# Feed-forward of six of eight tile pairs by one level of Strassen's scheme, with a ring of eight small weight pieces

## The chip, the cores and the metric

One Trainium2 chip, all 8 cores, each with the same program on its own two batch rows (16 rows in all) and its own copies of the weights. The time is device microseconds of the slowest core. Engines are named as in the profile: PE (TensorE matmul), PEld (its weight load), DVE (VectorE), ACT (ScalarE), POOL (GpSimd), SP (SyncE, which here only issues DMAs). Each engine works through its own queue in order; a step that waits holds back all that is queued behind it on that engine.

## The reference

Two decoder layers over x (16 x 2048 x 2048, float32), with per-row shift, scale and gate vectors computed from a condition c:

```
for l in range(2):
    sh_m, sc_m, g_m, sh_f, sc_f, g_f = split(silu(c) @ w_mod[l] + b_mod[l], 6)
    h = x * (1 + sc_m) + sh_m
    a, val, gate, z = split(h @ w_in[l])            # 512, 768, 768, 1536 columns
    y = concat(pool_mixer(a), conv_module(val, gate), sgu(z)) @ w_out[l]
    x = layer_norm(ALPHA * x + g_m * y)
    h = x * (1 + sc_f) + sh_f
    f = square(relu(h @ w_ff1[l])) @ w_ff2[l]       # 2048 -> 8192 -> 2048
    x = layer_norm(ALPHA * x + g_f * f)
```

## The kernel before

Channels lie on the 128 partitions, tokens along the free dimension. A tile is 512 tokens of one batch row with 16 channel chunks. A pair is two tiles, b = 0 and 1, one from each of the core's two rows. There are 8 pairs: n = 0 to 3 are layer 0 and 4 to 7 are layer 1. `make_plan` writes a list of steps, and each engine's program walks this list and takes the steps that concern it, so the order of the list is the order of every queue. Within a pair the list is cut into ticks. One tick is one group of 16 matmuls into one PSUM bank. Four stages follow each other:

- **in** (68 ticks): gate and val for six chunks c (4 ticks each, two tiles), with the conv steps between them; then `a`, `zv` (128x256 matmuls) and `zu`. Val products go to DRAM and back (`hs`), and so do conv results (`cs`); SP issues these DMAs in list order. Ticks 0 to 24 also carry the LayerNorm of the pair before on DVE and ACT (`Bg(ln_ff...)`), ticks 30 to 52 the loading of x.
- **out** (32 ticks): the output projection. In pair 0 the two tiles alternate on one weight unit, in the others tile 0 runs through first (`b` outside, `oc` inside).
- **ff1, ff2**: first half of the hidden layer (ff1 for j < 32), first half of ff2, second half of both. One tick of ff2 has 32 matmuls. `hstream` prepares the next pair's h beside the last ff2.

Weights come in units of 1 MB (128 x 4096 bf16: two column chunks of 16 blocks, or half a column of ff2). `Plan.steps` gives each unit a slot of a ring of `NSLOT = 3`, as soon as one is free. `mod` steps (32 matmuls of 2 columns on a unit of `w_mod`), the conv weights and the constants go through the same ring. A unit of kind cast is read as float32 by POOL's DMA queue and turned to bf16 on the way; if it is stored as well, SP writes it to a bf16 copy (`wb`), and later fetches are plain loads by SP.

```
spots = [s for s in range(NSLOT) if s not in live.values()]
if not spots:
    return
late = {"w": g < U_F1, "z": g < 3, "c": g < NCV, "m": False, "k": False}[kind]
how = "load" if kind == "k" else "cast" if kind == "m" or cnt <= late else "load"
...
bgs.append(Bg([lambda u=u: precast("w", U_GV + u) for u in range(6)], 198, 258))
mu = {1: range(48, 72), 2: range(72, 96)} if npair > 2 else {1: range(48, 96)}
if n in mu:
    bgs.append(Bg(mods(mu[n]), 118, 258))
```

So the first two fetches of a unit of layer 0's in and out stages are casts (the first only, for other units), layer 1's are cast and stored ahead of time in pair 3, and the 48 mod steps of layer 1 run beside the feed-forward of pairs 1 and 2.

Lines that the text names: L631 gate, val, a, zu; L646 conv; L683 zv; L707 out; L717 ff1; L727 ff2; L611 mod; L655 and L658 the sums of the convolution's LayerNorm; L665 and L667 those of the big LayerNorms. ff1 is evicted by ACT (L870, square) and DVE (L1065), ff2 and out by DVE (L1045, added to x), whose sums for the LayerNorm are built by ACT (L863, square) and POOL (L1163, L1168). L1051, L1057 and L817 apply the LayerNorm, L744 makes h, L935 is val on DVE, L1084 and L1077 issue the loads and casts.

## Time and profile before

| | |
|---|---|
| Runs shown | 10792.02 us median of 3 (10780.16 to 12075.75) |
| The profiled execution | 10792.16 us, span of the slowest core 10790.9 us |
| Cores | 10727.8 to 10790.9 us, granted TensorE clock 0.967 to 0.973 of full |
| PE busy | 10017.8 us (93%), 51336 matmuls |
| DVE, ACT, POOL busy | 28%, 24%, 14% |
| DMA | 1515.18 MB, mean 140 GB/s |

Busy PE does not mean PE at its peak; what a stage is worth is read from the waits inside it. A share of the DMA engines is the mean over the 16 engines of the core.

### The profile page before, as it was taken

Reading aid. Unit: us, or ns where it says so; the run is one execution under the profiler, and the core shown is the slowest. Engines: PE = TensorE matmul, PEld = TensorE weight load, DVE = VectorE, ACT = ScalarE, POOL = GpSimd, SP = SyncE. Lnnn points to the kernel's source line nnn. Section 1 sums busy time; section 2 is a strip of 40 time slices with the busy share of each in tenths; the row PEclk is TensorE's granted clock in tenths of the full one; section 3 lists DMA queues with packets and bytes.
Section 4 is the critical chain, followed back from the end, with each engine's and each line's share of the span. In section 5 each row is a group of like instructions: output and inputs, shape, how many; then the busy total and the mean of one; then the engine's idle time right before and its main releaser. Section 6 shows DMA issues by size and latency. Waiting matters only on the chain.

```text
span 10790.9 us, 133181 instructions; the slowest of 8 cores (10727.8 to 10790.9 us)
## 1 busy us (share of the span) xinstructions
PE 10017.8 (93%) x51336; PEld 4766.6 (44%) x51336; DVE 2967.9 (28%) x4255; ACT 2626.3 (24%) x3726; POOL 1533.5 (14%) x1521
## 2 busy tenths in 40 slices
PE   4779996999989999899998999989999899989998
PEld 2434443444444444444444444444445444444443
DVE  1331114411154112431124311342114411154112
ACT  1330123401144012430124301252013510144011
POOL 1120030300202002020021101220011200202002
PEclk9889998999999999999999999989999999999999
DMA  9687878544354443556544777733226322353224
GB/s 170 114 154 177 188 180 210 154 128 117 117 168 132 124 120 115 166 171 177 167 135 153 170 159 159 196 131 109 75 99 180 120 91 76 109 167 121 91 78 148
DMA packets 587390, 1515.18 MB, mean 140 GB/s; under 512 B 326928, under 2 KB 339472, under 8 KB 463888
## 3 DMA queue, kind: packets, MB, share of 16 engines
q1 hardware_dynamic: 488880, 1111.85, 31.0%
q0 software_dynamic: 88672, 327.70, 18.9%
q10 hardware_dynamic: 9216, 67.11, 1.6%
q8 instruction: 418, 6.85, 0.3%
q14 instruction: 204, 1.67, 0.1%
HBM read 1545.86 MB, written 288.36 MB: 170 GB/s over the span
## 4 chain that ended last, share of the span: by engine, by line
PE 79%; DMA 7%; DVE 5%; ACT 4%; issue 3%; SPq 1%; POOL 0%; DVEq 0%; ACTq 0%; POOLq 0%
PE ps L727 33%; PE ps L717 29%; PE ps L707 7%; PE ps L631 6%; DMA arena<-wmod 2%; DMA arena<-wsl 2%; PE ps L683 2%; ACT arena L807 1%; DMA arena<-wcvb 1%; DVE arena L1051 1%; DVE arena L1057 1%; DVE arena L935 1%; DMA arena<-hs 1%; PE ps L646 1%; ACT arena L817 1%
## 5 line engine op out<-in xcount | busy, mean ns | idle before, releaser
L717 PE MATMUL ps<-arena 128*128 128x512 bf16 x16384 | 3589.8, 382 | 89.5 <-ACT arena L744 53.1
L727 PE MATMUL ps<-arena 128*128 128x512 bf16 x16384 | 3540.9, 379 | 0.0
L717 PEld LDWEIGHTS ps<-arena 128*128 128x128 bf16 x16384 | 1606.7, 98 | 2051.9 <-issue 157.4
L727 PEld LDWEIGHTS ps<-arena 128*128 128x128 bf16 x16384 | 1602.1, 98 | 1930.6 <-issue 0.6
L870 ACT ACTIVATE arena<-ps 128x512 f32<-128x512 f32 x1024 | 608.8, 595 | 4416.3 <-PE ps L717 4413.9
L1045 DVE SCALAR_TENSOR_TENSOR arena<-ps,arena 128x512 f32<-128x512 f32 x768 | 575.4, 750 | 3614.7 <-PE ps L727 3122.5
L1065 DVE SCALAR_TENSOR_TENSOR arena<-ps,arena 128x512 bf16<-128x512 f32 x1024 | 707.3, 692 | 2776.9 <-ACT arena L870 2657.1
L631 PE MATMUL ps<-arena 128*128 128x512 bf16 x5632 | 1306.6, 390 | 54.8 <-DMA arena<-wb 37.0
L1163 POOL TENSOR_TENSOR arena<-arena 128x512 f32<-128x512 f32 x480 | 609.9, 1271 | 3742.0 <-DVE arena L1045 3741.0
L707 PE MATMUL ps<-arena 128*128 128x512 bf16 x4096 | 906.2, 383 | 48.2 <-DMA arena<-wsl 15.5
L631 PEld LDWEIGHTS ps<-arena 128*128 128x128 bf16 x5632 | 556.7, 100 | 733.6 <-issue 168.3
L863 ACT ACTIVATE arena<-arena 128x512 f32<-128x512 f32 x480 | 300.8, 628 | 1588.7 <-DVE arena L1045 1562.0
L707 PEld LDWEIGHTS ps<-arena 128*128 128x128 bf16 x4096 | 401.8, 99 | 543.5 <-issue 78.9
L1168 POOL TENSOR_TENSOR arena<-arena 128x512 f32<-128x512 f32 x480 | 607.3, 1265 | 65.2 <-ACT arena L863 65.2
L817 ACT ACTIVATE arena<-arena 128x512 f32<-128x512 f32 x512 | 414.9, 811 | 720.9 <-DVE arena L1057 716.5
L744 ACT ACTIVATE arena<-arena 128x512 bf16<-128x512 f32 x512 | 408.7, 804 | 324.0 <-DMA arena<-xp 127.2
L1077 POOL DMA_DIRECT2D arena<-wsl x185 | 133.2, 720 | 1999.9 <-PE ps L717 786.7
L683 PE MATMUL ps<-arena 128*128 128x256 bf16 x3072 | 382.0, 286 | 22.7 <-ACT arena L834 16.6
L1057 DVE TENSOR_TENSOR arena<-ps,arena 128x512 f32<-128x512 f32 x512 | 354.3, 692 | 54.5 <-DVE arena L1051 1.4
L1051 DVE SCALAR_TENSOR_TENSOR arena<-ps,arena 128x512 f32<-128x512 f32 x512 | 360.4, 704 | 0.0
L683 PEld LDWEIGHTS ps<-arena 128*128 128x128 bf16 x3072 | 313.2, 102 | 90.7 <-issue 29.9
L1077 POOL DMA_DIRECT2D arena<-wmod x96 | 69.1, 720 | 1533.2 <-PE ps L611 715.6
(80 smaller groups left out, 2937.7 us busy)
## 6 DMA issues: line engine op xcount, KB each, us to landing
arena<-wb SPq DMA_DIRECT2D x640, 1024.0 KB, 5.3
arena<-wsl POOLq DMA_DIRECT2D x185, 1024.0 KB, 11.4
wb<-arena SPq DMA_DIRECT2D x166, 1024.0 KB, 4.9
arena<-wmod POOLq DMA_DIRECT2D x96, 1024.0 KB, 9.3
arena<-wcvb SPq DMA_DIRECT2D x72, 640.0 KB, 5.9
arena<-x SPq DMA_DIRECT2D x32, 1024.0 KB, 14.7
xp<-arena ACTq DMA_DIRECT2D x32, 1024.0 KB, 7.6
arena<-xp SPq DMA_DIRECT2D x128, 256.0 KB, 3.2
```

Source lines behind the costliest of these rows:

```text
L631: m = e.matmul(ps, lhsT=wv[:, kc * 128:kc * 128 + 128], rhs=hT[b][:, kc, :], start=(kc == 0), stop=(kc == KC - 1))
L683: m = e.matmul(ps[:, 0:256], lhsT=hT[b][:, kc, tb * 128:(tb + 1) * 128], rhs=wv[:, kc * 256:(kc + 1) * 256], start=(kc == 0), stop=(kc == ...
L707: m = e.matmul(ps, lhsT=wv[:, kc * 128:kc * 128 + 128], rhs=yT[b][:, kc, :], start=(kc == 0), stop=(kc == KC - 1))
L717: m = e.matmul(ps, lhsT=wv[:, kc * 128:kc * 128 + 128], rhs=hT[b][:, kc, :], start=(kc == 0), stop=(kc == KC - 1))
L727: m = e.matmul(ps, lhsT=wv[:, j * 128:j * 128 + 128], rhs=h1T[b][:, j, :], start=(j == 0), stop=(j == 31))
L817: e.activation(out=xT[b][:, kc, :], in_=xT[b][:, kc, :], func=AF.Identity, scale=ppv(gn, l, kc), bias=ppv(bn, l, kc)).then_inc(*ev.up(act_ ...
L870: e.activation(out=ft[f][:, 0:T], in_=banks[bank[0]], func=AF.Square).then_inc(*ev.up(act_done, 1, ("f_sq", n, b, j)))
L1045: e.scalar_tensor_tensor(out=xT[b][:, oc, :], in0=banks[bank[0]], scalar=dsc(gm, l, oc, b), in1=xT[b][:, oc, :], op0=ALU.mult, op1=ALU.add ...
L1051: e.scalar_tensor_tensor(out=xT[b][:, kc, :], in0=banks[SUMB], scalar=-1.0 / D, in1=xT[b][:, kc, :], op0=ALU.mult, op1=ALU.add).then_inc(* ...
L1065: e.scalar_tensor_tensor(out=h1T[b][:, j % 32, :], in0=banks[bank[0]], scalar=0.0, in1=ft[f][:, 0:T], op0=ALU.is_gt, op1=ALU.mult).then_in ...
L1163: e.tensor_tensor(out=acc[b], in0=xT[b][:, 0, :] if oc == 1 else acc[b], in1=xT[b][:, oc, :], op=ALU.add).then_inc(*ev.up(pool_done, 1, (" ...
L1168: e.tensor_tensor(out=acq[b], in0=acq[b], in1=sq[sqt[0]], op=ALU.add).then_inc(*ev.up(pool_done, 1, ("acq", n, sub, b, oc)))
```

## The change

**Feed-forward.** In pairs 1, 2, 3, 5, 6 and 7 the two tiles are the rows of a 2x2 block matrix, and a weight matrix is cut in two halves along its input and two along its output. A block is one chunk of 128 outputs of each half. Before, it took 4 x 16 matmuls; now it takes 7 products of 8 matmuls (`prod`, L888), in the order 2, 5, 1, 4, 3, 7, 6, directly one behind the other. The products are built in three banks: product 4 adds onto 2 and 7 onto 4, 3 adds onto 5 and 6 onto 3, so a product waits for the eviction of what lies below it. The hidden layer runs in four passes q of 2048; ff1 of pass 0 stays plain, ff1 of passes 1 to 3 (type 1 blocks, 24 in a pair) and all of ff2 (type 2, 32 in a pair) are Strassen blocks. A type 2 block ends in six DVE additions onto x (`xt`, L1292, and `e2`, L1318), and in the last pass each of its four results also takes the LayerNorm sums. DVE builds the sums of activations (`hcomb`, `hcomb2`, `fcomb`, bf16, 128x512).

**Weight sums.** Pairs 0 and 4 stay plain, in the same four passes. Their 56 feed-forward units per layer are each cast once (kind `f`), DVE builds five sums of 128x1024 from each (`prep`), and SP writes seven pieces per unit to DRAM (`ws`, 1.75 MB). The Strassen pairs load pieces of 256 KB, one per product.

**Ring.** The ring has `NPIECE = 8` pieces of 256 KB. A 1 MB unit takes four pieces at 0 or 4, so the ring holds two units where it held three. Conv weights have buffers of their own, over the scratch of the LayerNorm sums: one buffer for conv steps 0 to 4, two from step 5 on. The constants are loaded and computed in every pair.

**Order.** Layer 1's 48 mod steps move from the feed-forward of pairs 1 and 2 to the in stages of pairs 1, 2 and 3 (16 each, ticks 4 to 66). Nothing is cast ahead for pair 1 or for layer 1: layer 1's units are cast in pair 4 and cast and stored in pair 5. The LayerNorm of both tiles of the last pair comes after the last matmul.

```
-SLOT = 8192
-NSLOT = 3
+PIECE = 2048
+NPIECE = 8
...
+                kind, g, keep = self.units[issued]
+                size = 1 if kind == "s" else 4
+                busy = {p for i in live for p in self.place[i]}
+                spots = [p for p in range(0, NPIECE, size) if not busy & set(range(p, p + size))]
...
+                how, store = "load", False
+                if kind in ("m", "f"):
+                    how = "cast"
+                elif kind in ("w", "z"):
+                    late = kind == "z" or g % NU < U_F1
+                    how = "cast" if cnt <= late else "load"
+                    store = how == "cast" and cnt == late
...
+        def prep(su, unit):
+            P.add("prep", l, su, unit, su % 2, P.turn(("st", su % 2), ("sstored", l, su)))
...
+        class Block:
...
+            def product(self, m):
+                if m == 2:
+                    self.b = P.bank()
+                    self.c = P.bank()
+                    self.a = P.bank()
...
+                bank = self.a if m == 1 else self.b if m in (2, 4, 7) else self.c
+                P.add("prod", m, self.key, unit, bank)
+                if m == 2:
+                    P.add("e_sb", self.key, self.b, self.t, self.twas)
+                elif m == 5:
+                    P.add("e_g", self.key, self.c, self.t)
+                elif m == 1:
+                    P.add("e_t", self.key, self.a, self.t)
...
+        def chain(blocks):
+
+            order = [(blk, m) for blk in blocks for m in (2, 5, 1, 4, 3, 7, 6)]
...
+            for q in range(NPASS):
+                last = len(ticks)
+                chain([Block(2, q, i) for i in range(8)]
+                      + [Block(1, q + 1, i) for i in range(8) if q + 1 < NPASS])
...
-            bgs.append(Bg([lambda u=u: precast("w", U_GV + u) for u in range(6)], 198, 258))
-        if l == 0 and n > 0:
-            mu = {1: range(48, 72), 2: range(72, 96)} if npair > 2 else {1: range(48, 96)}
-            if n in mu:
-                bgs.append(Bg(mods(mu[n]), 118, 258))
...
+        elif l == 0:
+            a, z = 48 + 48 * (p - 1) // (npair - 1), 48 + 48 * p // (npair - 1)
+            bgs.append(Bg(mods(range(a, z)), 4, 66))
+        at(10, lambda: P.add("consts", l, n, P.bank(), P.bank()))
...
-    for f in ln_ff(NP_ - 1, 1):
-        f()
+    for b in range(2) if plain_ff(NP_ - 1) else range(2):
+        for f in ln_ff(NP_ - 1, b):
+            f()
...
+                    if m in (1, 2, 5):
+                        ps = take(bank)
+                    else:
+                        ps = banks[bank[0]]
+                        if m == 4:
+                            pe.wait_ge(("sb", *key))
+                        elif m == 3:
+                            pe.wait_ge(("g", *key))
+                        else:
+                            pe.wait_ge(("read", "21" if m == 7 else "12", *key))
+                    pe.wait_ge(("unit", i))
```

**PE, start of the in stage of pair 2, before.** L665 and L667 are the LayerNorm sums of the pair before, L646 is conv.

```order
324 L727 MATMUL ps<-arena 128x512 x1024
325 L631 MATMUL ps<-arena 128x512 x16
326 L665 MATMUL ps<-arena 128x512
327 L667 MATMUL ps<-arena 128x512
328 L631 MATMUL ps<-arena 128x512 x128
329 L646 MATMUL ps<-arena 128x128 x20
330 L631 MATMUL ps<-arena 128x512 x32
331 L646 MATMUL ps<-arena 128x128 x20
332 L631 MATMUL ps<-arena 128x512 x32
333 L646 MATMUL ps<-arena 128x128 x20
```

**The same place of PE with the change.** L759 is gate and val (was L631), L740 is mod (was L611), L774 is conv (was L646), L749 the constants.

```order
309 L759 MATMUL ps<-arena 128x512 x64
310 L740 MATMUL ps<-arena 128x2 x32
311 L759 MATMUL ps<-arena 128x512 x48
312 L740 MATMUL ps<-arena 128x2 x32
313 L759 MATMUL ps<-arena 128x512 x16
314 L774 MATMUL ps<-arena 128x128 x20
315 L759 MATMUL ps<-arena 128x512 x32
316 L774 MATMUL ps<-arena 128x128 x20
317 L749 MATMUL ps<-arena 128x512
318 L749 MATMUL ps<-arena 128x256
```

A mod step now stands about every fourth group, right behind the last group that uses a gate and val unit.

**SP, the same stage with the change.** L1548 and L1555 write and read `hs`, L1565 writes `cs`, L1371 loads a 1 MB unit of the ring, L1390 loads conv weights.

```order
293 L1555 DMA arena<-hs 128x8x64 x2
294 L1390 DMA arena<-wcvb 128x2560
295 L1548 DMA hs<-arena 128x8x64 x2
296 L1371 DMA arena<-wb 128x4096
297 L1555 DMA arena<-hs 128x8x64
298 L1565 DMA cs<-arena 128x512
```

The gate and val unit for chunk c + 1 (row 296) is issued behind the `hs` writes of the last val groups of chunk c.

**DVE, two type 2 blocks of pair 1 with the change.** L1277 is `e_g`, L1284 `e_t`, L1292 the two `xt`, L1318 the four `e2`.

```order
1084 L1277 TENSOR_TENSOR arena<-ps,arena 128x512
1085 L1284 TENSOR_TENSOR arena<-ps,arena 128x512
1086 L1292 SCALAR_TENSOR_TENSOR arena<-arena 128x512 x2
1087 L1318 SCALAR_TENSOR_TENSOR arena<-ps,arena 128x512 x4
1088 L1277 TENSOR_TENSOR arena<-ps,arena 128x512
1089 L1284 TENSOR_TENSOR arena<-ps,arena 128x512
1090 L1292 SCALAR_TENSOR_TENSOR arena<-arena 128x512 x2
1091 L1318 SCALAR_TENSOR_TENSOR arena<-ps,arena 128x512 x4
```

Before, DVE had one L1045 per 32 matmuls of ff2 there; now it has eight operations per block of 56 matmuls.

## Rows read from the trace of the kernel before

**Rows 1.** The page: its head and PE's line of part 1.

```profile
span 10790.9 us, 133181 instructions; the slowest of 8 cores (10727.8 to 10790.9 us)
PE 10017.8 (93%) x51336; PEld 4766.6 (44%) x51336; DVE 2967.9 (28%) x4255; ACT 2626.3 (24%) x3726; POOL 1533.5 (14%) x1521
```

**Rows 2.** The chain that ended last, one whole ff2 stage: start, duration, what.

```profile
1379.98 221.01 PE ps L727 x1024
```

**Rows 3.** Waits of PE over the span: total us, times, longest.

```profile
PE ps L611 <- DMA arena<-wmod: 153.1, 26, 18.0
PE ps L658 <- ACT arena L790: 132.7, 9, 16.9
```

**Rows 4.** Busy time by window: last three columns granted clock, DMA share, GB/s.

```profile
7520.00:7730.00 210.00, 210.00 (x974) 95.22 (x973) 22.55 (x31) 0.00 (x0) 0.00 (x0) 1.00 0.22 80
6230.00:6440.00 210.00, 210.00 (x975) 95.20 (x973) 23.25 (x31) 0.00 (x0) 10.71 (x15) 1.00 0.78 160
9250.00:9460.00 210.00, 210.00 (x975) 95.21 (x974) 23.27 (x31) 42.08 (x63) 71.00 (x57) 1.00 0.34 114
5590.00:5700.00 110.00, 100.68 (x565) 50.70 (x564) 81.75 (x88) 40.16 (x52) 0.13 (x2) 0.95 0.72 202
1700.00:1800.00 100.00, 63.55 (x361) 33.67 (x362) 39.20 (x54) 15.46 (x23) 15.29 (x28) 0.80 0.97 215
1600.80:1938.70 337.90, 240.00 (x1414) 133.50 (x1413) 151.23 (x209) 123.88 (x166) 32.20 (x53) 0.85 0.79 190
5586.00:5865.30 279.30, 231.12 (x1414) 131.26 (x1413) 153.34 (x225) 123.79 (x166) 13.02 (x30) 0.91 0.55 165
```

**Rows 5.** The page, parts 3 and 6: a DMA queue's share, and median us to landing.

```profile
q0 software_dynamic: 88672, 327.70, 18.9%
arena<-wb SPq DMA_DIRECT2D x640, 1024.0 KB, 5.3
arena<-wmod POOLq DMA_DIRECT2D x96, 1024.0 KB, 9.3
arena<-wcvb SPq DMA_DIRECT2D x72, 640.0 KB, 5.9
```

**Rows 6.** Groups by form: busy us, mean ns of one, then idle before.

```profile
L870 ACT ACTIVATE arena<-ps 128x512 f32<-128x512 f32 x1024 | 608.8, 595 | 4416.3 <-PE ps L717 4413.9 <-DVE arena L1065 2.4
L1045 DVE SCALAR_TENSOR_TENSOR arena<-ps,arena 128x512 f32<-128x512 f32 x768 | 575.4, 750 | 3614.7 <-PE ps L727 3122.5 <-PE ps L707 492.2
L1057 DVE TENSOR_TENSOR arena<-ps,arena 128x512 f32<-128x512 f32 x512 | 354.3, 692 | 54.5 <-DVE arena L1051 1.4
L1029 DVE TENSOR_TENSOR arena<-arena 128x512 bf16<-128x512 f32 x96 | 66.5, 693 | 50.0 <-ACT arena L849 34.7 <-DVE arena L1022 10.4 <-ACT arena L790 2.8
L1163 POOL TENSOR_TENSOR arena<-arena 128x512 f32<-128x512 f32 x480 | 609.9, 1271 | 3742.0 <-DVE arena L1045 3741.0
```

**Rows 7.** Timeline: two handovers, PE to ACT and DVE to PE.

```profile
10756.85 1.10 PE L667 MATMUL ps<-arena 128*128 128x512 f32 x2
10758.05 0.60 ACT L797 ACTIVATE arena<-ps 128x512 f32<-128x512 f32 x1 [3.19 <-PE ps L667]
...
481.03 0.69 DVE L1029 TENSOR_TENSOR arena<-arena 128x512 bf16<-128x512 f32 x1 [0.17 <-DVE arena L1022]
481.87 0.38 PE L707 MATMUL ps<-arena 128*128 128x512 bf16 x1 [1.95 <-DVE arena L1029]
```

**Rows 8.** Timeline of DVE and SP in pair 2's in stage: a val, the next load.

```profile
3005.31 2.45 DVE L935 TENSOR_TENSOR arena<-ps,arena 128x512 bf16<-128x512 f32 x1
3008.36 1.12 SPq L1084 DMA_DIRECT2D arena<-wcvb  x1
```

**Rows 9.** Timeline of PE: a group before an idle, one behind it, and zv groups.

```profile
8300.01 3.61 PE L631 MATMUL ps<-arena 128*128 128x512 bf16 x16
8307.74 6.54 PE L631 MATMUL ps<-arena 128*128 128x512 bf16 x16 [4.12 <-DMA arena<-wb]
...
366.79 10.64 PE L683 MATMUL ps<-arena 128*128 128x256 bf16 x96
```

More of the change, by code:

```diff
@@ L121, in steps @@
     def steps(self):
-        out, live, last, issued = [], {}, {}, 0
-        freed, at, fetched = {}, {}, {}
+        out, live, last = [], {}, {}
+        freed, fetched, stored = {}, {}, set()
+        self.place = {}
+        issued = 0
         def fill():
@@ L243, in pair @@
         first = p == 0
+        plain = plain_ff(n)
         ticks, att, bgs = [], {}, []
@@ L323, in ff2 @@
[L323 to L329 removed]
+            if names:
+                P.done(unit, ("ff1_pe", n, q, b, j), *names[1:])
+            P.add("ff1", n, q, b, j, half, unit, P.bank(), f, P.turn(("ft", f), ("f", n, q, b, j)))
@@ new lines, in ff1_plain, with tick @@
+        def ff1_plain(q):
+            def tick(i, b, half, begin, end):
+                g = l * NU + U_F1 + q * 8 + i
+                kind = "w" if q == 0 else "f"
+                unit = held("ff", kind, g, begin)
+                su = (q - 1) * 8 + i
+                ff1(b, q, i, half, unit, end and ((0,) if q == 0 else (0, ("astored", l, su), ("prep", l, su))))
+                if begin and q > 0:
+                    prep(su, unit)
+                if q == 0 and not plain and b == 1 and half == 1:
+                    P.add("fcomb", n, q, i)
+            if q == 0:
+                for b in range(2):
+                    for i in range(8):
+                        for half in range(2):
+                            ticks.append(lambda i=i, b=b, half=half: tick(i, b, half, half == 0, half == 1))
+            else:
+                for i in range(8):
+                    for k in range(4):
+                        ticks.append(lambda i=i, k=k: tick(i, k // 2, k % 2, k == 0, k == 3))
@@ new lines, in ff2_plain, with tick @@
+        def ff2_plain(q):
+            def tick(i, k):
+                b, half = k % 2, k // 2
+                g = l * NU + U_F2 + q * 8 + i
+                su = 24 + q * 8 + i
+                unit = held("ff", "f", g, k == 0)
+                ff2(b, q, i, half, unit, (0, ("astored", l, su), ("prep", l, su)) if k == 3 else None)
+                if k == 0:
+                    prep(su, unit)
+            for i in range(8):
+                for k in range(4):
+                    ticks.append(lambda i=i, k=k: tick(i, k))
```

673 lines of the change are left out of this document (452 added, 221 removed).

## The prediction, made before the changed kernel was run

> **What bounds the kernel now.** I read the page first: PE is busy 93% of a span of 10790.9 us [rows 1]. Then the chain that ended last: a whole ff2 stage stands in it as one piece, 1024 matmuls in 221.01 us [rows 2], so 0.2158 us per matmul with no wait inside. A group of 16 takes 3.45 us, a product of 8 takes 1.73. The waits of PE [rows 3] name no feed-forward line among their largest: they are the casts of w_mod (153.1 us, nearly all ahead of pair 0's first group) and the LayerNorm of the convolution (132.7 us, 16.5 per in stage). The windows [rows 4] then separate the stages. Feed-forward windows have granted clock 1.00 and a DMA share of 0.22 with plain loads and 0.78 with cast and store. In stages run at 0.85 to 0.91 clock, with DMA shares of 0.79 (pair 1, 337.9 us) and 0.55 (pair 4, 279.3 us). So feed-forward is bound by the matmul count, and fewer matmuls come off the end in full if nothing new waits. The in stages are where a thinner supply of weights shows at once.
>
> **What the change takes away.** A Strassen pair has 56 blocks of 56 matmuls where 64 stood: 448 fewer, 2688 in six pairs. At 0.2158 us [rows 2] that is -580 us. Everything else in the change costs.
>
> **Blocks of seven products.** A result is read about 0.3 us after its last matmul's slot (PE's modelled end to ACT is 0.10 us [rows 7], and the modelled end lies 0.17 behind the slot), and PE follows a DVE end by 0.15 us [rows 7]. Count from the start of a type 2 block. Product 1 ends at 5.2, `e_t` runs 5.5 to 6.2 (0.69 [rows 6]), the two `xt` have the size of L1029 (0.69, and DVE starts independent operations closer than that) and end near 7.5, then the addition for 21 (0.75 [rows 6]) ends at 8.25 and lets product 7 start at 8.4. Its turn is 8.6. So it fits, with 0.2 us to spare. Type 1 frees that bank by one ACT relu of 0.6 us [rows 6] and has more. Passes 0 to 2: no stall.
> In the last pass each result also passes POOL, two additions of 1.27 us [rows 6], and ACT's square of the next result waits for a scratch buffer until POOL is done; `e_sb` of the next block is queued behind that and comes near 5.4 to 6.2 instead of 2.6, while product 4 wants it at 5.2. That costs 0.6 to 1.4 us in each of 48 blocks: 29 to 67 us, I take 45.
> The sums of activations are all-bf16 tensor_tensor, which no row shows. Priced like L1029 (0.69, mixed types [rows 6]) the last `fcomb` of a pass ends 0.95 us after its first user wants it; 18 passes make 17 us. Below: an operation on half the bytes may be quicker, 0 us. I take 17.
> The Trainium skill (VectorE: DVE Perf Modes, section "Mode 2×_1P") says that such an operation gives two results per cycle when all tensors are 16-bit; then this term would be 0 and the sum 17 us lower.
>
> **Loads of pieces.** A product wants 256 KB per 1.73 us, 152 GB/s. A window with 30 h loads of 256 KB beside the plain ones has DMA share 0.34 at 114 GB/s against 0.22 at 80 [rows 4]: near 300 GB/s at full share. So the stream needs about half of it, eight pieces ahead, and 0.8 in the last pass with the h loads. Hidden; 0 us.
>
> **The plain pairs' feed-forward.** The queue of casts took 18.9% of the span for 327.70 MB [rows 5]: 6.5 us of all 16 engines per 1 MB unit. A plain load takes 0.22 of 13.8 us [rows 4], 3.0. A `f` unit now costs 6.5 + 1.75 x 3.0 = 11.8 us of DMA in its 13.8 us of matmuls (share 0.85; cast and store have 0.78 now). With two units in the ring the next cast starts when the last unit ends and has 13.8 us; it needs 9.3 [rows 5] plus 0.4 for issue, and the large store starts only about 8 us in, when `prep` is done. It fits; 10 us for entries and a slow landing or two.
>
> **The ring of two large units.** This is the large cost. Before, the third slot let the next unit load while a mod unit and the present one held two.
> Pairs 2 and 3: from tick 8 of the in stage on, the mod unit is used at the same tick at which the gate and val unit ends, so the next weight unit gets its place only when it is wanted. SP has it queued behind the last val (DVE 2.45 us, SP's next load 0.6 us after it [rows 8]), so it is issued 3.4 us late and lands in 5.3 [rows 5] to some 7 with a cast beside it; less 0.8 us of mod matmuls that is 9 us, five times: 45. Twice after `a`, without val: 6 each, 12. First mod, cast 9.3 us [rows 5] with one group to hide it: 6. In the zv part (1.8 us a group [rows 9]) five casts and four loads have two to four groups ahead of them: 26. Together 89. Clock: a group behind an idle of 4.12 us took 6.54 us where 3.61 is usual [rows 9]; ten idles at 2.5 us: 25. Less what these stalls hide, half of the LayerNorm waits that stand there now (16.5 us for one of the two [rows 3]) and the waits for conv weights: -25. So 89 per pair, 178.
> Pair 1: its in stage has 0.79 x 337.9 = 267 us of DMA [rows 4]. Six gate and val units are now cast and stored (+6.5 each) and 16 mod casts come in: 410 us. At the highest share that a window shows, 0.97 [rows 4], that is 423, at 0.93 it is 441: +94. The out stage starts with one unit ahead fewer: +12. Sum 106.
> Pair 5: 0.55 x 279.3 = 154 us of DMA [rows 4], plus 14 units (6.5 each) and 12 conv units (4.1 each) cast and stored instead of loaded: 294 us. The first 110 us are at 0.72 already [rows 4], so it is crowded there; at a mean share of 0.84 the stage takes 350: +70.
> Pair 4: casts only, +25 in the in stage (first 110 us: 79 + 47 us of DMA); out with tile 0 first gives a unit 6.9 us, while cast and use of one slot take 16.6 per two units, +11, and cast and store 9.8 per unit, +23; ff1 the same for eight units, of which before paid most, +5; clock +10. Sum 74.
> Pair 0: casts and 48 mods through two slots: in +40 (four units of 8 to 9 us that are wanted at once, the others 1 to 3), out +18, ff1 and the eight mods in it +55. Sum 113.
> Pairs 6 and 7: conv steps 0 to 4 share one buffer; a load of 5.9 us [rows 5] against 6.9 between them: +10 in all.
>
> **Small terms.** Constants in six more pairs at 1.7 us of float32 matmuls (two of 512 columns take 1.10 [rows 7]): +10. The LayerNorm of tile 0 of pair 7 was hidden beside the last ff2; now it stands in front of tile 1's. From the sums of tile 1 to the end it is 10790.9 - 10756.9 = 34 us now [rows 1, 7]: +33.
>
> **Sum.** -580 + 45 + 17 + 10 + 178 + 106 + 70 + 74 + 113 + 10 + 10 + 33 = +86 us. The profiled execution took 10792.16 us, as the median of the runs (10792.02), so 10,880 us, 0.8% slower. That is inside 2% (10,576 to 11,008), about what a measurement of this kernel can tell from no change.
>
> **Rivals.**
> 1. *The ring hides more than I count.* If stalls are only what the DMA's own work forces (about 150 us in pairs 1, 4 and 5) and the mod casts land in time, 10792 - 580 + 105 (blocks, constants, tail) + 150 = 10,470 us. For it: PE waits overlap other waits. Against it: in the order the load stands behind the step that frees its slot, and half of the ring is occupied until then. 14%.
> 2. *The last `f` cast doesn't land.* Slower: the deciding point is a landing of 13.4 us after issue. The share of 0.85 is close to full and all eight cores do it at once. A shortfall of 3 us in each of 112 units is 336 us: 11,216 us. Against: 0.78 was carried without any idle. 10%.
> 3. *The seven products stall on their evictions.* It decides when `e2` for 21 ends later than 8.45 us into the block; I have 8.25. 1 us per block in 336 blocks: 11,216 us. Against: type 1 has more room. 10%.
> 4. *The clock falls in the chain.* With the clock at its lower level (1.2 GHz) for a tenth of 18816 x 0.2158 = 4060 us, +406 us: 11,290 us. Against: six zv groups of 1.77 us each, every one in a new bank, ran at full rate [rows 9]. 4%.
> The Trainium skill (TensorE: Matmul & The Clock Gate, section "A second HAM failure mode: psum-queue depth-cycling") describes a kernel that lost throughput by changing PSUM banks every iteration; that is rival 4, and the zv row speaks against it here.
> 5. *Fewer matmuls aren't there.* The order has 18816 matmuls of L888 in six runs of 3136; this has no chance worth a number.
>
> **How the numbers follow.** 62% for my case, with 10,880 as its centre; 10,620 if the ring costs 60% of what I count, 11,050 to 11,170 if it costs 130% and the last pass its upper bound. Rival 1 keeps 14%, rivals 2 and 3 10% each, rival 4 4%. The range 10,600 to 11,200 us leaves out rival 1 and rival 4 and the ends of 2 and 3. Faster by over 2%: rival 1 and a little of mine, 0.16. Slower by over 2%: rivals 2 to 4 and the upper end of mine, 0.27. Within: 0.57.
>
> **What the profile after would show.** Feed-forward of pairs 2 and 3 at 3648 matmuls in about 795 us with idle only in its last pass; L888 at 0.216 us. In stages of pairs 2 and 3 at 365 us with PE idle ended by wb and wmod, clock near 0.8. Pair 1's in stage near 430 to 450 us, DMA share over 0.9. No PE idle in `f` stages. The tail after the last matmul near 72 us. I'm wrong if PE waits on ACT or DVE stand in passes 0 to 2, if `f` casts take over 13 us, or if the in stages of pairs 2 and 3 grow by less than 50 us.

## The result, and the profile after

The changed kernel takes 11,077 us (11,076.66 and 11,082.8) against 10,780 to 10,792: ratio 1.0272, 95% interval 1.0228 to 1.0316, 2.7% slower. The forecast was 10,880 us, 0.8% slower. Other executions, of every kernel here, take some per cent longer because the cores of one die run at a lower granted clock; they are left out on all sides, and where such a die stands in a profile (e1, e9, e11), a core of the other die is read. The profiled execution took 11,076.66 us, 284.5 more than that of before, where the sum said 86.

The page after, its head, PE's line and the queue of casts; they answer to [rows 1] and [rows 5]:

```profile
span 11075.5 us, 141993 instructions; the slowest of 8 cores (11045.2 to 11075.5 us)
...
PE 9618.1 (87%) x48672; PEld 4536.9 (41%) x48672; DVE 4677.3 (42%) x7331; ACT 3173.6 (29%) x4638; POOL 1573.5 (14%) x1573
...
q0 software_dynamic: 97920, 358.64, 19.5%
```

PE has 400 us less work and stands still 684 us more. The matmuls are gone: 2664 fewer, which is the 2688 of the sum less 24 for the constants. That PE's busy time fell by 400 us and not by 580 comes in part from the same waits, since a group of matmuls behind an idle takes longer (below): PE's busy time in pair 2's in stage rose from 230 to 265 us, and only 13 us of that are mod steps. The question is where the waiting is. The waits of PE over the span, which answer to [rows 3] (total us, times, longest):

```profile
PE ps L740 <- DMA arena<-wmod: 254.8, 47, 18.3
PE ps L759 <- DMA arena<-wb: 175.3, 18, 18.4
PE ps L759 <- DMA arena<-wsl: 162.7, 19, 22.1
PE ps L786 <- ACT arena L956: 133.1, 8, 16.9
```

wmod (before: 153.1) and the weights of gate and val (L759) lead. No line of the seven products is among them. The windows of pair 1's, pair 2's and pair 4's in stages, of the five plain stages of pair 0 from its second ff1 on, and of pair 1's chain of products say the same; they answer to [rows 4] (window, length, busy PE, PEld, DVE, ACT, POOL, granted clock, DMA share, GB/s):

```profile
1783.80:2270.30 486.50, 281.40 (x1929) 155.46 (x1928) 155.50 (x231) 124.22 (x166) 51.10 (x79) 0.77 0.83 183
3215.20:3627.20 412.00, 265.09 (x1929) 149.92 (x1928) 154.56 (x231) 124.45 (x167) 33.23 (x53) 0.81 0.61 155
...
5889.10:6219.10 330.00, 258.93 (x1416) 140.31 (x1416) 154.79 (x230) 123.52 (x166) 36.13 (x60) 0.81 0.66 139
...
1104.50:1657.10 552.60, 552.60 (x2562) 250.52 (x2561) 231.04 (x360) 56.72 (x95) 28.67 (x40) 1.00 0.78 210
...
2531.80:3215.20 683.40, 679.19 (x3137) 304.17 (x3136) 298.35 (x493) 191.05 (x312) 67.65 (x55) 1.00 0.59 164
```

The chain runs at clock 1.00 with 4.2 us of idle in 683.4; these five plain stages have none at all. Pair 2's in stage has 147 us of idle at a DMA share of only 0.61: it waits for transfers while the DMA engines are far from full.

Lengths of stages in us, read off PE's timeline (first matmul of a stage to first matmul of the next), on the slowest core of each profile. Feed-forward is all from ff1 to the next pair.

| | before | after | difference | forecast |
|---|---|---|---|---|
| pair 0: in, out, feed-forward | 331, 179, 946 | 388, 224, 1026 | +57, +45, +80 | +40, +18, +55 |
| pair 1: in, out | 338, 124 | 486, 140 | +149, +15 | +94, +12 |
| pair 2: in | 277 | 412 | +135 | +89 |
| pair 3: in | 281 | 418 | +137 | +89 |
| pair 4: in, out, feed-forward | 279, 114, 906 | 330, 162, 941 | +51, +48, +35 | +25, +34, +15 |
| pair 5: in | 289 | 366 | +77 | +70 |
| pairs 6 and 7: in | 276, 280 | 280, 277 | +4, -3 | +5, +5 |
| feed-forward of pairs 1, 2, 3, 5, 6, 7 | 912, 912, 912, 893, 893, 895 | 805, 806, 809, 807, 807, 804 | -107, -107, -103, -86, -86, -91 | 795 in pairs 2 and 3 |
| last matmul of ff2 or a product to the end | 38 | 71 | +33 | +33 |

The differences add up to 283 us.

**One period of pair 2's in stage.** PE's waits in that stage are led by the weight units:

```profile
PE ps L759 <- DMA arena<-wb: 84.4, 9, 18.2
```

PE's timeline (start, duration, what, idle before it and what ended it) has the last gate and val group of a unit, a mod step, and the first group of the next unit:

```profile
3282.02 3.62 PE L759 MATMUL ps<-arena 128*128 128x512 bf16 x16
3285.47 0.94 PE L740 MATMUL ps<-arena 128*128 128x2 bf16 x32
3302.70 6.04 PE L759 MATMUL ps<-arena 128*128 128x512 bf16 x16 [16.29 <-DMA arena<-wb]
```

The same stretch on DVE, POOL and SP. L1336 and L1342 are the LayerNorm of pair 1, L1128 is val on DVE, L1367 issues the next mod cast, L1371 loads the unit that PE waits for:

```profile
3285.77 0.68 DVE L1336 SCALAR_TENSOR_TENSOR arena<-ps,arena 128x512 f32<-128x512 f32 x1
...
3286.55 0.69 DVE L1342 TENSOR_TENSOR arena<-ps,arena 128x512 f32<-128x512 f32 x1
3286.97 0.72 POOL L1367 DMA_DIRECT2D arena<-wmod  x1 [24.37 <-PE ps L740]
3287.16 2.43 DVE L1128 TENSOR_TENSOR arena<-ps,arena 128x512 bf16<-128x512 f32 x1
...
3289.72 0.37 SPq L1548 DMA_DIRECT2D hs<-arena  x1
3290.19 0.63 SPq L1371 DMA_DIRECT2D arena<-wb  x1
3290.92 2.46 SPq L1555 DMA_DIRECT2D arena<-hs  x1
```

And the issues of that stretch, with KB and us from issue to landing:

```profile
arena<-wmod POOLq DMA_DIRECT2D x1, 1024.0 KB, 9.8
...
arena<-wb SPq DMA_DIRECT2D x1, 1024.0 KB, 12.4
```

PE could use the next unit at 3286.4. Its load is issued 3.8 us later, since SP has it behind the write of the last val and DVE works on the LayerNorm ahead of that val. The sum had 3.4, so that part was right. But it is under way 12.4 us, beside and behind a mod cast issued 3.2 us before it; the sum had given it 5.3 to 7. Of the four periods from here on the idles are 16.29, 15.43, 15.41 and 18.22 us, where the sum had 9.

### The profile page after: what moved, and what is told of

Its sections match the earlier page's. It is cut to its first block, busy times and chain, and to the rows that moved or that the text cites. A ratio compares the mean times of both kernels' runs of the same rounds, so it can differ in the third digit from the quotient of the medians.

```text
span 11075.5 us, 141993 instructions; the slowest of 8 cores (11045.2 to 11075.5 us)
## 1 busy us (share of the span) xinstructions
PE 9618.1 (87%) x48672; PEld 4536.9 (41%) x48672; DVE 4677.3 (42%) x7331; ACT 3173.6 (29%) x4638; POOL 1573.5 (14%) x1573
## 3 DMA queue, kind: packets, MB, share of 16 engines
q0 software_dynamic: 97920, 358.64, 19.5%
## 4 chain that ended last, share of the span: by engine, by line
PE 70%; DMA 15%; DVE 4%; ACT 4%; issue 3%; SPq 2%; POOL 1%; DVEq 0%; ACTq 0%; POOLq 0%
PE ps L888 35%; PE ps L845 12%; PE ps L835 6%; PE ps L855 6%; PE ps L759 6%; DMA arena<-wsl 5%; DMA arena<-wmod 3%; DMA arena<-wb 2%; PE ps L811 2%; DMA arena<-hs 1%; SPq L1571 1%; ACT arena L973 1%; DMA arena<-wcv 1%; DMA arena<-wz 1%; DVE arena L1336 1%
## 5 line engine op out<-in xcount | busy, mean ns | idle before, releaser
L888 PE MATMUL ps<-arena 128*128 128x512 bf16 x18816 | 4076.9, 379 | 23.6 <-ACT arena L1042 13.6
L888 PEld LDWEIGHTS ps<-arena 128*128 128x128 bf16 x18816 | 1824.6, 98 | 2275.0 <-issue 108.0
L845 PE MATMUL ps<-arena 128*128 128x512 bf16 x7168 | 1600.9, 386 | 108.4 <-ACT arena L905 71.6
L759 PE MATMUL ps<-arena 128*128 128x512 bf16 x5632 | 1368.5, 403 | 343.0 <-DMA arena<-wb 175.3
L845 PEld LDWEIGHTS ps<-arena 128*128 128x128 bf16 x7168 | 709.7, 99 | 997.9 <-issue 184.9
L835 PE MATMUL ps<-arena 128*128 128x512 bf16 x4096 | 932.7, 390 | 112.0 <-DMA arena<-wsl 84.6
L759 PEld LDWEIGHTS ps<-arena 128*128 128x128 bf16 x5632 | 570.5, 103 | 1064.4 <-issue 539.6
L855 PE MATMUL ps<-arena 128*128 128x512 bf16 x4096 | 905.3, 384 | 58.7 <-DMA arena<-wsl 58.7
L1318 DVE SCALAR_TENSOR_TENSOR arena<-ps,arena 128x512 f32<-128x512 f32 x768 | 574.6, 749 | 479.9 <-PE ps L888 479.9
L1035 ACT ACTIVATE arena<-ps 128x512 f32<-128x512 f32 x448 | 264.8, 592 | 1705.6 <-PE ps L845 1586.4
L1348 DVE SCALAR_TENSOR_TENSOR arena<-ps,arena 128x512 bf16<-128x512 f32 x448 | 308.5, 690 | 906.2 <-ACT arena L1035 904.7
L1042 ACT ACTIVATE arena<-ps 128x512 f32<-128x512 f32 x336 | 197.2, 587 | 1666.4 <-PE ps L888 1666.4
L835 PEld LDWEIGHTS ps<-arena 128*128 128x128 bf16 x4096 | 406.5, 100 | 629.3 <-issue 182.1
L855 PEld LDWEIGHTS ps<-arena 128*128 128x128 bf16 x4096 | 403.6, 99 | 557.7 <-issue 88.9
L1303 DVE TENSOR_TENSOR arena<-ps,arena 128x512 f32<-128x512 f32 x288 | 199.1, 691 | 785.5 <-PE ps L888 785.5
L811 PE MATMUL ps<-arena 128*128 128x256 bf16 x3072 | 407.8, 296 | 92.4 <-DMA arena<-wz 48.5
## 6 DMA issues: line engine op xcount, KB each, us to landing
arena<-x SPq DMA_DIRECT2D x32, 1024.0 KB, 13.6
```

The source lines that it names most:

```text
L759: m = e.matmul(ps, lhsT=wv[:, kc * 128:kc * 128 + 128], rhs=hT[b][:, kc, :], start=(kc == 0), stop=(kc == KC - 1))
L811: m = e.matmul(ps[:, 0:256], lhsT=hT[b][:, kc, tb * 128:(tb + 1) * 128], rhs=wv[:, kc * 256:(kc + 1) * 256], start=(kc == 0), stop=(kc == ...
L835: m = e.matmul(ps, lhsT=wv[:, kc * 128:kc * 128 + 128], rhs=yT[b][:, kc, :], start=(kc == 0), stop=(kc == KC - 1))
L845: m = e.matmul(ps, lhsT=wv[:, kc * 128:kc * 128 + 128], rhs=hT[b][:, kc, :], start=(kc == 0), stop=(kc == KC - 1))
L855: m = e.matmul(ps, lhsT=wv[:, j * 128:j * 128 + 128], rhs=fT[b][:, j, :], start=(j == 0), stop=(j == KC - 1))
L888: x = e.matmul(ps, lhsT=wv[:, kk * 128:kk * 128 + 128], rhs=rhs, start=(kk == 0 and m in (1, 2, 5)), stop=(kk == 7), skip_group_check=True)
```

## Experiments

A ratio is given where there were executions enough for an interval. Stage lengths are from PE's timeline.

**e3: the mods alone, in the kernel before.**

```
-            mu = {1: range(48, 72), 2: range(72, 96)} ...
...
-                bgs.append(Bg(mods(mu[n]), 118, 258))
+            a, z = 48 + 48 * (n - 1) // (npair - 1), 48 + 48 * n // (npair - 1)
+            bgs.append(Bg(mods(range(a, z)), 4, 66))
```

> The kernel before, ring of three, with the one edit that layer 1's 48 mod steps go where the changed kernel has them: 16 in the in stage of each of pairs 1, 2 and 3, ticks 4 to 66. Theory A (it takes both, the mods there and only two places): with the third place the next weight unit is loaded while the mod unit is held, and the in stages of pairs 2 and 3 grow from 277 and 281 us to some 300 to 310 (13 us of it mod matmuls, which the feed-forward of pairs 1 and 2 loses); 10,840 us. Rival (mods in an in stage cost this with any ring): in stages of 390 to 410 us, 11,080 us.

Measured: 10,971 and 10,980 us, ratio 1.0156 (1.0127 to 1.0186). In stages of pairs 1, 2, 3: 410, 349, 349 us. PE's waits in pair 2's:

```profile
PE ps L630 <- DMA arena<-wb: 34.0, 6, 7.6
PE ps L682 <- DMA arena<-wzb: 21.1, 2, 14.2
...
PE ps L610 <- DMA arena<-wmod: 10.8, 3, 7.8
```

Between the two theories: with three places the mods cost 73 us in pair 2's in stage (13 of them its own matmuls), while the changed kernel, with two, has 135. So about half of the damage there comes from where the mods were put. The other half comes with the smaller ring on top; the changed kernel's other differences cost nothing in the in stages of pairs 6 and 7, where no mods stand.

**e7: the smaller ring alone, in the kernel before.** The edit is `NSLOT = 2`.

> The kernel before, with a ring of two large units instead of three and nothing else changed: the price of the smaller ring by itself. The changed kernel has this ring, and in its pairs 6 and 7, where no mods stand, the in stages take 280 and 277 us as before. Theory A (a place fewer costs only where another user of the ring stands between the weight units): in stages of pairs 2, 3, 5, 6 and 7 within 8 us of 277 to 289; pair 0 (48 mods among cast units) 100 to 150 us longer, pair 1 some 35 us, the feed-forward of pair 3 with its 37 casts and stores ahead up to 100 us; 11,050 us. Rival (the smaller ring costs everywhere): in stages of pairs 2 to 7 longer by 20 us or more each.

Measured: 11,760 and 11,762 us, ratio 1.0887 (1.0840 to 1.0934), some 700 us above theory A. In stages of pairs 2 to 7 take 312 to 322 us, which is the rival's number: theory A left out that in this kernel the conv weights go through the ring too, 12 units an in stage. In pair 2's, PE's wait for gate and val units is now

```profile
PE ps L631 <- DMA arena<-wb: 31.7, 5, 7.1
```

The changed kernel gave them buffers of their own, and its pairs 6 and 7 lose nothing; this fits, but no run takes these buffers away from it. The mods in the feed-forward of pairs 1 and 2 cost 123 and 122 us there, the 37 units cast and stored ahead in pair 3 another 165. For pair 0 the run is the nearest comparison, though its conv weights stand in the ring too: in 410, out 225, first ff1 350 instead of 331, 179, 279: +79, +47, +71, and +143 over the whole feed-forward. The changed kernel has +57, +45 and, over its whole feed-forward, +80. So the smaller ring is enough to cost what pair 0 lost; how much of e7's loss is the conv weights was not taken apart.

**e4: the mods two ticks later in the changed kernel.** `Bg(mods(range(a, z)), 6, 68)` instead of 4, 66.

> The changed kernel, with the 16 mod steps of pairs 1, 2 and 3 spread over ticks 6 to 68 instead of 4 to 66: two ticks later, so a mod unit is used after the second group of a gate and val unit and not after its fourth. The same loads, casts and matmuls, the same ring. Theory A: the next gate and val unit is issued two groups and some conv matmuls (8 to 10 us) earlier and the mod cast now has those 8 to 10 us to land in 11; the stall of a period falls from 16 to 4 to 8 us: 45 us less in pairs 2 and 3 each, 30 in pair 1, 10,955 us. Rival (the in stage carries more DMA work than it has time for, so the stall is only moved to another wait): the sum of waits stays, 11,077 us.

Measured: 11,019 us. In stages of pairs 1, 2, 3: 478, 380, 378 us (486, 412, 418 before this edit). PE's waits in pair 2's:

```profile
PE ps L740 <- DMA arena<-wmod: 57.2, 14, 10.1
PE ps L759 <- DMA arena<-wb: 28.9, 5, 11.7
```

The wait for the unit falls from 84.4 to 28.9, that for the cast rises from 16.8 to 57.2. That is 58 us in all, half of the 122 expected: two groups (8 to 10 us) are less than a cast needs. Since the order alone gives 32 and 40 us back in pairs 2 and 3 with the same bytes, these stages weren't short of DMA time. Pair 1, at a DMA share of 0.83, gets only 8 us back where 30 were expected.

**e2: the mod units not cast.**

```
+            if how == "cast" and kind == "m" and g >= 48:
+                v = U_F1 + g % 8
...
+                eng.dma_start(out=slot(i, BF16, 0, UE), in_=wb_d[v * 128:(v + 1) * 128, :])...
```

> The changed kernel, with the 48 mod units of layer 1 read as bf16 from a copy of other weights, by the same queue and at the same place, instead of cast from float32; so layer 1's shift, scale and gate vectors are wrong, and each of these loads moves half the bytes out of DRAM. Every wait and every place in the order stays. In the changed kernel a gate and val load is issued 4.7 us after PE wanted it and is 12 us under way, beside the mod cast, and PE idles 16 us in each of four periods of pair 2. Theory A (places in the ring and order): the late issue stays, the load is under way 8 to 10 us instead of 12, and PE's wait for it falls to 12 to 14 us; the waits for wmod itself (17 to 26 us per pair) nearly go; 10,970 us. Theory D (the bytes of the casts are the cause): the waits fall to the 5 us that a load alone takes or less; the in stages of pairs 2 and 3 near 320 us; 10,830 us.

Measured: 11,006 and 11,009 us, nearer theory A, and 36 us above it. In stages 451, 382, 384 us. Waits of PE in pair 2's, and the units' way in the middle of that stage:

```profile
PE ps L759 <- DMA arena<-wb: 74.8, 9, 14.7
...
PE ps L740 <- DMA arena<-wb: 4.0, 2, 3.4
```

```profile
arena<-wb POOLq DMA_DIRECT2D x5, 1024.0 KB, 8.5
arena<-wb SPq DMA_DIRECT2D x5, 1024.0 KB, 8.2
```

With half the bytes in the transfer ahead of it the unit is under way 8.2 us instead of 12, and the period's idle is 11.4 instead of 16. What a cast costs over a plain read of half the bytes (its bytes and its conversion, which this run takes away together) is somewhat over a quarter of the stall, the place and the order the rest. The period's first group:

```profile
3314.82 5.35 PE L759 MATMUL ps<-arena 128*128 128x512 bf16 x16 [11.40 <-DMA arena<-wb]
```

**e1: the mods in the chain of products.** The unit is asked for 10 ticks ahead of its use:

```
...
-            bgs.append(Bg(mods(range(a, z)), 4, 66))
+            bgs.append(Bg(early_mods(range(a, z)), 140, 460))
```

> The changed kernel, with the 16 mod steps of each of pairs 1, 2 and 3 taken out of the in stage and spread over passes 0 to 2 of the Strassen chain, each unit asked for about ten products ahead of its use. The ring, the blocks and all else stay. Theory A (the mod unit and the gate and val unit give up their places in the ring at the same tick, so the next weights are issued only when they are wanted): the in stages of pairs 2 and 3 fall from 412 and 418 us to about 285 to 295, that of pair 1 from 486 to about 400; the chains grow by 13 us each (512 matmuls of 2 columns); 10,775 us. Theory B (the ring of two large units is too short for an in stage, whatever stands in it): the in stages keep their stalls and lose only the mod matmuls; about 11,050 us. Theory C (the mods cost the same wherever the ring is short: they take half of it, and the chain stalls on its pieces): in stages as in A, but idle of PE on pieces in the chains of 50 us or more each; about 10,950 us.

Measured: 10,989 us. In stages of pairs 1, 2, 3: 372, 283, 283 us, as A said and for pair 1 better. But the chains take 770, 768 and 780 us instead of 683, with some 50 us of idle on pieces in each (49.2 in pair 2's) and 13 us of mod matmuls: theory C. Of the 378 us won in the three in stages 264 come back in the chains.

**e5: pieces may pass a waiting mod unit.**

```
+                if not spots and (keep or kind == "m" and g >= 48):
...
+                    issued = next((i for i in waiting[1:3] if self.units[i][0] == "s"), None)
...
+                    spots = [p for p in range(NPIECE) if p not in busy and not kept[0] <= p < kept[0] + 4]
```

> The kernel of e1_mods_in_chain, with one more change in how places of the ring are given: while a mod unit waits for its four places side by side, pieces queued behind it may take places of the other half. In e1 nothing was issued from the time the mod unit stood at the head of the queue until the last of four products had freed its half (six products), and in the chains of pairs 1 to 3 PE idled 2.6 to 4.1 us on a piece before each mod: 50 us a pair, and slower products behind each idle; the chain took 770 us instead of 683. Theory (the stall is that gap in the order of issue): chains of 697 to 705 us, 10,790 us in all. Rival (half a ring of pieces is too little beside a cast whoever goes first): the idle stays at 30 us or more a pair, chains of 740 us or more, 10,910 us.

Measured: 10,974 us, chains 768, 768, 774: the rival, and the idle on pieces in pair 2's is still 49.5 us. The theory fell, and the trace of this run gave the next one. PE's timeline in pair 2's chain (L911 is a product, L763 a mod; a few matmul records are missing in this trace, so 94 stands for 96), then POOL's issue of the cast:

```profile
3846.90 20.88 PE L911 MATMUL ps<-arena 128*128 128x512 bf16 x94
3871.26 15.66 PE L911 MATMUL ps<-arena 128*128 128x512 bf16 x63 [3.48 <-DMA arena<-ws]
3886.76 0.94 PE L763 MATMUL ps<-arena 128*128 128x2 bf16 x32
```

```profile
3861.42 0.71 POOL L1390 DMA_DIRECT2D arena<-wmod  x1 [39.26 <-PE ps L911]
```

The issues from 3862 on, KB and us to landing; the last three pieces are issued near 3864, 3866 and 3868:

```profile
arena<-wmod POOLq DMA_DIRECT2D x1, 1024.0 KB, 9.5
arena<-ws SPq DMA_DIRECT2D x1, 256.0 KB, 8.5
...
arena<-ws SPq DMA_DIRECT2D x1, 256.0 KB, 7.3
...
arena<-ws SPq DMA_DIRECT2D x1, 256.0 KB, 6.2
...
arena<-ws SPq DMA_DIRECT2D x1, 256.0 KB, 5.1
```

Four pieces issued 2 us apart land within some 2 us of each other, from 0.3 us after the cast on. The first, issued 1.2 us behind the cast at 3862.67, takes 8.5 us where 2.7 is the median of the changed kernel; PE wanted it at 3867.8 and resumed at 3871.26. Half a ring is four pieces, 6.9 us of products at most, and that is less than 8.5.

The packets of the two queues show what the pieces meet. First the second from 3864 to 3865, in which the queue of casts (q0) is alone, then that from 3868 to 3869, in which the pieces' queue (q1) is at work too (packets, MB, share of the 16 engines):

```profile
q0 software_dynamic: 40, 0.16, 92.5%
...
q0 software_dynamic: 39, 0.16, 78.5%
q1 hardware_dynamic: 38, 0.08, 22.8%
```

No packet of a piece shows before 3866, over 3 us after its issue, which is longer than a usual piece's whole 2.7 us. From then on the queues alternate, 38 packets against 39. But a packet of the cast moves 4 KB and one of a piece 2 KB, so the pieces get a third of the bytes until the cast ends. What holds them back for the first 3 us the trace doesn't tell.

The Trainium skill (DMA: Bandwidth & Descriptors, section "Queues, rings and completion order") says that each DMA engine takes turns between the queues that have work, a packet at a time. The trace agrees once the pieces' packets have begun, with 38 against 39.

**e8 and e12: the casts in quarters.** From e1, each mod cast as four DMAs, four products apart, the unit asked for 16 ticks ahead of its use instead of 10:

```
+        return [f for u in us for f in [lambda u=u: take(u)] + [
+            lambda u=u, k=k: P.add("quarter", held[u], "m", u, k) for k in (1, 2, 3)] + [lambda u=u: use(u)]]
```

> The kernel of e1_mods_in_chain, with each mod cast of the chains split in four DMAs of a quarter unit, issued four products apart, so that the same bytes come in four portions. In the trace of e5_pieces_pass_mods a piece of 256 KB issued 1 us behind a mod cast took 8.5 us to land and the next ones 7.3, 6.2 and 5.1, where 2.7 is usual: all landed at one time, with the cast. Half a ring is 4 pieces of 1.73 us, 6.9 us ahead, less than that. Theory (a piece issued behind a cast lands no earlier than the cast, so the size of the cast is the stall): a quarter delays the pieces by some 3 us, they still land in time, PE's idle on pieces falls from 50 us a pair to under 8, chains of 697 to 705 us, 10,780 us. Rival (the place is short, four pieces ahead don't do beside any cast): idle of 30 us or more a pair, 10,900 us or more.

Measured: 10,781 and 10,786 us, where 10,780 was expected. Chains 702.7, 701.1 and 707.4 us. Waits of PE in pair 2's chain, that window, and the issues of pair 1's:

```profile
PE ps L906 <- DMA arena<-ws: 3.0, 5, 1.0
PE ps L906 <- ACT arena L1060: 2.7, 4, 0.7
```

```profile
3660.00:4361.00 701.00, 689.74 (x3579) 316.37 (x3648) 300.58 (x509) 190.90 (x312) 101.93 (x119) 1.00 0.73 184
```

```profile
arena<-ws SPq DMA_DIRECT2D x223, 256.0 KB, 3.3
arena<-wmod POOLq DMA_DIRECT2D x45, 256.0 KB, 5.2
```

The share is 0.73; the chain of e5, with the same bytes in 767 us, had 0.60. PE waits 3 us for pieces, not 50, with the same ring and the same bytes. So the stall came from a cast issued as one piece of work. The run changes two things together, the size of a DMA and the time between the DMAs, and four quarters issued at once were not tried; which of the two it needs is open. With the ring of two and the seven products left as they are, the change's 285 us are gone.

> The kernel of e8_casts_in_quarters once more, beside the kernel before on the same chip, for their ratio: e8 took 10,781 us where the kernel before took 10,792. Expected: a ratio within 0.5% of 1. Other than that would mean that e8's two times don't stand for it.

Measured beside the kernel before: 10,774 to 10,806 us, ratio 0.9991 (0.9971 to 1.0011). So it is as fast as the kernel before and no faster.

**e6, e9, e10, e11: casting ahead for layer 1.** e6 is e5 with 24 mods in each of the chains of pairs 1 and 2, and in pair 3's:

```
+            ahead = [("w", NU + g) for g in range(U_F1)] + [("z", 3 + g) for g in range(3)]
+            bgs.append(Bg([f for kind, g in ahead for f in early_copy(kind, g)], 140, 460))
```

> The kernel of e5_pieces_pass_mods, with the 48 mods in the chains of pairs 1 and 2 only (24 each), and in the chain of pair 3 the 22 in and out units of layer 1 cast and stored ahead, as the kernel before did in pair 3: the cast is issued, the store 6 products later, the place given back 6 products after that. Pairs 4 and 5 then load these units as bf16. Theory (in pairs 4 and 5 the casts of these units are what the in and out stages wait for): pair 4's in stage 330 to about 300 us, its out stage 160 to 115, pair 5's in stage 370 to about 320; the chain of pair 3 within 20 us of the others; about 140 us less than e5, 10,650 us. Rival 1 (the conv casts and hs transfers alone keep the in stages crowded): in stages of pairs 4 and 5 fall by under 15 us each, 10,730 us. Rival 2 (a half ring all along, at a DMA share over 0.9, starves the chain of pair 3): that chain 750 us or more, 10,710 us or more.

Measured: 11,007 and 11,018 us, where the theory had 10,650, ratio 1.0194 (1.0150 to 1.0238). Pair 4: in 299, out 117; pair 5: in 317, as the theory said. But the chains of pairs 1, 2, 3 take 819, 814, 834 us (rival 2, in all three).

e9 is e6 with casts and stores in quarters:

> The kernel of e6_copies_in_chain (24 mods in each of the chains of pairs 1 and 2, the casts and stores ahead of layer 1's 22 in and out units in the chain of pair 3), with every cast and every store of a copy in the chains split in four DMAs, spread over the products. Theory: chains of pairs 1 and 2 near 710 us (819 and 814 in e6), that of pair 3 near 720 us (834 in e6, its 684 plus what a DMA share over 0.9 costs), pairs 4 and 5 as in e6; 10,690 us, which would be under the kernel before. Rival (pair 3's chain is short of DMA time, not of portions): that chain stays over 780 us, 10,770 us.

Measured: 10,840 us, and 10,976 in the profiled execution, of which a core with a span of 10,833 us is read. Chains 765, 765, 764: neither. They stay far above the theory's 710 to 720, and pair 3's is below the 780 of the rival. In pairs 1 and 2 PE now waits 27 and 37 us for the mods' last quarter, which is issued 2.7 products ahead of its use; in pair 3 it waits 57 us for pieces, at a DMA share of 0.84, as the rival's reason would have it. The window of pair 3's chain:

```profile
5008.70:5772.70 764.00, 693.49 (x3074) 299.10 (x3136) 300.00 (x494) 191.62 (x312) 117.74 (x146) 0.99 0.84 207
```

e10 keeps the conv weights in the first pair of a layer: `"cast" if p < 1 else "load", p == 0` instead of `p < 2` and `p == 1`.

> The kernel of e9_quarters_and_copies, with the conv weights of each layer stored in the first of its pairs, so that pairs 1 and 5 load them as bf16 where they were cast and stored there (DMA share 0.83 and 0.81 in their in stages; pairs 0 and 4 have 0.6). Theory (the casts and stores of conv weights are what pairs 1 and 5 wait for by hs and wcv, 85 us in each): the in stages of pairs 1 and 5 fall by 30 us each, those of pairs 0 and 4 grow by 10; 40 us less than e9, 10,650 us. Rival (the work only moves): pairs 0 and 4 grow by as much as 1 and 5 fall, no change.

Measured: 10,811 us, 29 less than e9, one execution each, so the total by itself says little; the theory had 40 less. Pair 1's in stage 375 to 329, pair 5's 317 to 275, more than the 30 each of the theory; pair 0's +13, pair 4's +28, and the chains of pairs 1 to 3 together +37. So much of the work moved, and why the chains grew was not taken apart.

e11 puts together what paid: e8, the conv weights of e10, a gap ahead of each mod's use, and copies of the 8 out units only.

> The kernel of e8_casts_in_quarters (16 mods a chain, casts in quarters), with the conv weights kept in the first pair of each layer as in e10_conv_kept_first, and only the 8 out units of layer 1 cast and stored ahead, in quarters, in the chain of pair 3, whose mods stand 12 products apart for it. Terms, from the stage times of e8, e9 and e10: pair 1's in stage 371 to 330 us, pair 0's in stage +13, pair 4's out stage 165 to 117, pair 4's in stage 0 to +15, pair 5's in stage 369 to some 345, pair 3's chain 707 to some 740. Theory (these terms add): 10,781 - 41 + 13 - 48 + 10 - 24 + 33 = 10,725 us. Rival (the copies cost the chain of pair 3 as much as in e10, 80 us for 22 units in DMA time, and what they save comes back as longer casts in pairs 4 and 5): no faster than e8, 10,780 us.

Measured: 10,704 us, beside 10,800 to 10,816 of the kernel before on the same chip, 0.9% less; it rests on one execution, so there is no interval. Pair 1's in stage 323 us, pair 4's out stage 117, pair 3's chain 745, pair 4's in stage 351 (329 in e8), pair 5's 331. The theory had 10,725: the terms added, to 21 us.

## Why the prediction was wrong, step by step

- **The count of matmuls and the blocks of seven.** The count was right, and passes 0 to 2 run without stalls beyond 0.5 us a time. Pairs 5 and 6 give back 86 us of feed-forward; -96.7 plus the block terms of 10.3 made -86.4. That the two agree is luck: the chain of pair 5 takes 683.7 us, which is 6.9 above 3136 matmuls at full rate and not 10.3, and the other 3.4 us stand in the first ff1, where PE waits 8.0 us for h (4.6 before), a cost that the sum did not have. Pairs 1 to 3 give more (103 to 107), since mods and casts ahead had left their feed-forward too; this the sum did not have either. It is most of the 61 us by which the feed-forward of all six pairs came out better.
- **Last pass (45 us).** The mechanism is there, the size was too large. PE waits for `e_sb` (L1042) four times or fewer in the last pass of each pair, 0.9 us at most:

```profile
PE ps L888 <- ACT arena L1042: 13.6, 20, 0.9
```

- **`fcomb` (17 us).** Wrong; no product waits for it. An all-bf16 tensor_tensor of 128x512 takes 0.425 us, one that reads float32 from PSUM 0.688:

```profile
L1264 DVE TENSOR_TENSOR arena<-arena 128x512 bf16<-128x512 bf16 x192 | 81.7, 425 | 228.2 <-ACT arena L1059 223.2
...
L1277 DVE TENSOR_TENSOR arena<-ps,arena 128x512 f32<-128x512 f32 x336 | 231.2, 688 | 558.8 <-PE ps L888 398.9 <-ACT arena L1042 159.9
```

  The Trainium skill (VectorE: DVE Perf Modes, section "Mode 2×_1P") has two results per cycle there; the trace agrees with the direction (0.425 against 0.688 us, 1.6 times as fast), and the term goes.
- **Loads of pieces; `f` casts.** Right where the stages follow each other: no wait of the chain ends on `ws`, and at a share of 0.78 with whole units the five plain stages have no idle. Not so at both ends of a plain feed-forward, where the sum had 10 us for both pairs together. The last ff2 of pairs 0 and 4, where the h loads come on top, takes 127 and 132 us instead of 110.5, with 13.6 and 15.4 us of waits for casts. At the start casts are waited for too: 16.4 us in pair 0's first ff1, 26.2 in its first ff2, 19.5 in pair 4's first ff1.
- **The ring of two large units.** This step failed, by size and not by mechanism. With the entries of the plain feed-forward and the constants the sum had 571 us for all in and out stages and the feed-forward of pairs 0 and 4; they measure 830. For the in stages of pairs 1 to 3 it had 272 us and they measure 421; for pairs 0 and 4 it had 187 and they measure 316; for pair 5 it had 70 and 77 is measured, where the forecast length of 350 us was set against pair 4's 279.3 before; against pair 5's own 289 it meant 61. In pairs 2 and 3 the load was late as forecast (3.8 us against 3.4) but took 12.4 us and not 5.3 to 7. The sum took the page's median landing, which is made of plain loads with little beside them, for a load that is always issued just behind a 1 MB cast. e4 and e2 show the two parts of it: 32 us of pair 2's in stage go when the mod steps stand two ticks later, 30 when the transfer ahead is a plain one of half the bytes. e1 shows the whole: with the mods out of the stage it takes 283 us. In pair 1 the work of the DMA engines was right (0.83 of 486.5 is 404 us, the sum had 410), but they reached a share of 0.83 and not 0.93 to 0.97. In pair 0 a few units of 8 to 9 us were counted as wanted at once; in e7 one place less costs 197 us up to the end of its first ff1.
- **Tail and constants.** 71 us after the last product (72 forecast); pairs 6 and 7 together 1 us longer in the in stage where the sum had 10 and the constants as well.
- **Rivals.** None came in. The ring hid less than counted, not more (1). The `f` casts landed (2). No product waited for `e2` beyond 0.5 us (3). The clock in the chain is 1.00 (4); it is 0.81 in pair 2's in stage, where the group behind an idle of 16.29 us took 6.04 us instead of 3.62, 2.4 us more, where the sum had 2.5. The slower result came from a step that was priced, not from a rival.

Open: what holds a piece for the first 3 us behind a cast, and whether e8 needed the smaller DMAs or only the time between them. Nor was pair 4's out stage (+48) taken apart, beyond e6, which brings it back to 117 us when its units come as bf16.

## What to carry to other kernels

Take the landing time of a load from a place in the trace where the same transfers stand ahead of it, not from the page's median, and compare it with how far ahead the ring lets it be issued. A small just-in-time stream and a large transfer don't get along by their shares of bandwidth: cut the large one into portions shorter than the stream's lead, and spread them, as e8 did. When a ring gets smaller, list every user of it (here mods, conv weights and casts with their stores): in pairs 6 and 7 the weight stream by itself lost nothing with two places, and each other user did.

## What the runs showed of the hardware

- A load of 256 KB issued behind a 1 MB cast took 8.5 us where 2.7 is the median; with casts of 256 KB spread among the loads their median is 3.3.
- Beside such a cast the two queues alternated packet by packet, 39 of 4 KB against 38 of 2 KB in 1 us, but the loads' first packet came over 3 us after issue.
- A 1 MB load behind such a cast took 12.4 us, behind a bf16 load of the same size 8.2.
- Seven products with their evictions ran at 0.2179 us per matmul (683.4 us for 3136), 1% above the plain stages' 0.2158, with banks changing every 8 matmuls and granted clock 1.00.
